# A decoder layer on 8 cores: the low parts of the weight blocks outside the attention are all computed by VectorE

## The chip, the cores and the metric

The kernel runs on the 8 cores of one Trainium2 chip. Each core computes 128 of the 1024 rows of the output and reads all weights itself; the cores do not talk to each other. A time is the device time of the slowest core in microseconds (us). Of the kernel before, three runs gave 524.32, 543.94 and 522.11 us, median 524.32; its profiled execution took 528.53 us.

## The reference

One decoder layer, float32, SEQ = D_MODEL = 1024:

```python
h = _rmsnorm(x, g_pre_mix)
z = h @ w_in                      # queries, keys, values, gates, merge logits
y_a = _nsa(...)                   # sparse attention: compressed / selected / window branches, 16 heads
y_r = silu(g_r) * norm(_retention(q_r, k_r, v_r))
m_a, m_b = split(sigmoid(m_logit))
mix = (m_a * (y_a @ w_branch_a) + m_b * (y_r @ w_branch_b)) @ w_out
x = x + _rmsnorm(mix, g_post_mix)
h = _rmsnorm(x, g_pre_ffn)
f = (silu(h @ w_ffn_gate) * (h @ w_ffn_up)) @ w_ffn_down      # D_FF = 2816
x = x + _rmsnorm(f, g_post_ffn)
```

## The kernel before

**Split products.** Nearly every float32 product is made of three matmuls on split operands (`matmul3`, lines 325 to 327): hi·hi, lo·hi and hi·lo, where hi is the operand rounded to the type `float32r` and lo the rest. The weights lie in memory as blocks of 128 x 2048 float32 (1 MB). For each block SyncE issues the load (`load_sp`, line 274), ScalarE copies it to hi (`split_act`, line 278), and a third engine computes lo = raw - hi: VectorE (`split_dve`, line 321) or GpSimd (`split_pool`, line 301; in halves `half_split_pool`, line 308). The list `POOL_SPLITS` says which blocks are GpSimd's; TensorE waits on one of two semaphores accordingly (`wait_split`). The hi and lo parts of a block share one slot. A slot is loaded again only when TensorE has multiplied the block that was in it; up to the attention 4 slots go round (`ring`), in the FFN 7 (`ring`, `late`, `last`).

**Stages.** In the first stage TensorE builds the keys, values and the retention state of all 8 row chunks. In the second it projects the queries of the own chunk (blocks B_QA to B_QA+3), the gate block, B_QR and B_VR, and turns keys for the attention. The third is the attention, with projections between its steps; the low parts of its blocks are halved between its engines as before. The fourth has the branch and output projections (blocks up to B_FFN) and then the FFN: blocks B_FFN to B_FFN+32. FFN step j multiplies two blocks of gate and up columns (24 matmuls of 512 columns), turns the hidden rows of step j-2 and multiplies one `w_ffn_down` block (`DOWN`, 12 matmuls of 512 columns) for step j-3. There are 11 steps; the down blocks are B_FFN+8, +11, ... +29 and the last three.

**Order.** Every engine has its own instruction list, written out by hand in the order of the code and executed in that order; semaphores tie them together. In the FFN, VectorE does per step: the low parts of its blocks (`ffn_splits`), then `ffn_hidden` (line 1702, waits for ScalarE's silu), then the low part of the turned hidden rows (`hidden_lo_dve`, line 1635), for which the down product waits. ScalarE does per step the hi copies of all three blocks, then silu (line 1608), then the hi part of the turned rows. Between the output projection and the FFN lies a norm: VectorE forms `x_mid_gained` (lines 1675 and 1681), TensorE turns it, VectorE computes its low part (line 1472) and `x_mid` (lines 1684 and 1688).

Of the kernel before, what the change touches and what calls it, by code (L numbers as in the profile page):

```python
# [44 lines left out]
B_KV, B_KR, B_KW, B_QA, B_GATE, B_QR, B_VR, B_FILL = 0, 2, 4, 5, 9, 10, 12, 16  # L45
# [4 lines left out]
B_WO, B_FFN = B_WA + 4, B_WA + 8  # L50
# [6 lines left out]
B_W1 = NB  # L57

ATT_SPLITS = range(B_FILL + 4, B_WA + 3)
POOL_SPLITS = [B_QA + 2, B_FILL + 1, B_FILL + 2, B_FILL + 3, *ATT_SPLITS, B_FFN + 2, *DOWN[:-3]]  # L60
WHOLE = (B_WO, B_WO + 1)
BLOCK_WIDTH = {b: KC * 48 if b == B_GATE else BLOCK for b in range(NB)}

# [30 lines left out]
def layer(nc, xt_d, x_d, w_d, const_d, rope_d, pad_d, gain_d, out_d):  # L94
    with ExitStack() as ctx:
# [860 lines left out]
            nc.vector.bn_stats(bst[:, h, :], ret[:, h, :]).then_inc(bn, 1)  # L956

        def stage2_dve(dve):
            split_dve(dve, B_QA + 1)
            split_dve(dve, B_QA + 3)  # L960
            split_dve(dve, B_GATE)
            turned_keys_dve(dve, T_KS0)
            turned_cmp_dve(dve, T_KC0)
            turned_cmp_dve(dve, T_VC0)
# [98 lines left out]
            nc.gpsimd.tensor_tensor(flat, flat, glog[:], ALU.mult).then_inc(r_y, 1)  # L1063

        def stage2_pool(pool):
            split_pool(pool, B_QA + 2)
            pool.wait_ge(qa_out, 1)
            rope_pool(pool, qrow[:, 0:HALF], qt[:], const[:, C_ROPEA:C_ROPEA + 96], 8, 32, q_roped)

# [579 lines left out]
        def stage4_dve(dve):  # L1649
# [29 lines left out]
            rows_dve(dve, 4)  # L1679
            dve.wait_ge(o_nrm, 1)  # L1680
            nc.vector.tensor_tensor(h2[:, half(1)], ps[:, 5, :], xg[:, half(1)], ALU.add).then_inc(h_row, 1)
            split_dve(dve, B_FFN + 1)
            for g in range(2):
                nc.vector.scalar_tensor_tensor(out=x2[:, half(g)], in0=ps[:, 6 + g, :], scalar=tot[:, 5:6],
                                               in1=gain[:, 0, half(g)], op0=ALU.mult, op1=ALU.mult).then_inc(o_nrm, 1)
# [35 lines left out]
        def stage4_pool(pool):  # L1721
            pool.wait_ge(m_sig, 1)
            pool.wait_ge(pv_done, PV_GROUPS)
            nc.gpsimd.tensor_tensor(tb[:], ret[:].rearrange("p h e -> p (h e)"), mlog[:, D:2 * D], ALU.mult).then_inc(b_out, 1)
            pool.dma_start(gain[:, 1, :], gain_d[:, 1, :]).then_inc(late_loaded, 16)
            pool.dma_start(xown[:], x_d[OWN * P:S, :]).then_inc(late_loaded, 16)
            pool.dma_start(gain[:, 0, :], gain_d[:, 0, :]).then_inc(mid_loaded, 16)
            pool.wait_ge(late_loaded, 32)
            nc.gpsimd.tensor_tensor(xg[:], xown[:], gain[:, 1, :], ALU.mult).then_inc(x_gained, 1)
            pool.wait_ge(x_gained, 1)  # L1730
            pool.wait_ge(mid_loaded, 16)
            nc.gpsimd.tensor_tensor(gain[:, 1, :], gain[:, 1, :], gain[:, 0, :], ALU.mult).then_inc(x_gained, 1)
            pool.dma_start(gain[:, 2, :], gain_d[:, 2, :]).then_inc(end_loaded, 16)
            for b in POOL_SPLITS:
                if b > B_WO:
                    split_pool(pool, b)


        @block.sync
# [147 lines left out]
```

## Time and profile before

| | |
|---|---|
| median of the runs | 524.32 us |
| profiled execution | 528.53 us |
| span of its slowest core | 526.7 us |
| TensorE busy (matmul) | 479.7 us, 91% |
| VectorE busy | 369.1 us, 70% |
| ScalarE busy | 295.7 us, 56% |
| GpSimd busy | 291.7 us, 55% |
| low parts by VectorE, line 321 | x28 in the ring slots, mean 3075 ns |
| low parts by GpSimd, line 301 | x10 in the ring slots, mean 5088 ns |

The span is the time from the first to the last instruction of a core; 1.8 us of the execution's time lie around it. Busy shares are averages over stages with different limits. PEclk is the clock granted to TensorE as a part of full speed. In the trace's rows, the brackets give how long an engine sat idle before an instruction and what it waited for. A duration of a matmul row is the time from its start to its modelled end; matmuls overlap.

### The profile page before, as it was taken

What the parts mean: (1) busy time and instruction counts of PE and PEld (TensorE: products, weight loads), DVE (VectorE), ACT (ScalarE), POOL (GpSimd) and SP (SyncE); (2) the same over time, 40 slices, a digit from 0 to 9 for tenths busy, and PEclk for the clock granted to TensorE, in tenths of its full rate; (3) what the DMA queues carried; (4) which work ended last, traced back from release to release, by engine and by line L of the source; (5) the groups of instructions that cost most, each with busy time, mean ns of one, the idle gap of its engine ahead of it and who ended that gap; (6) DMA issues with size and microseconds to landing.
All of it is one profiled execution on the core that took longest, in us unless ns stands there. A gap on an engine that the chain in (4) does not pass through costs nothing.

```text
span 526.7 us, 6766 instructions; the slowest of 8 cores (516.7 to 526.7 us)
## 1 busy us (share of the span) xinstructions
PE 479.7 (91%) x2461; PEld 402.1 (76%) x2461; DVE 369.1 (70%) x524; ACT 295.7 (56%) x474; POOL 291.7 (55%) x234
## 2 busy tenths in 40 slices
PE   0898999999999997989959899999799799999995
PEld 0676888888887897968858788888675587888884
DVE  2537839536529893877878786877667989987563
ACT  3454343333244763658857477667556597666632
POOL 1366435734538289086769768668945324663510
PEclk9999999999999897999989899999999888888887
DMA  7946221021062899224422234262879999999921
GB/s 223 327 162 193 82 80 66 15 81 40 1 235 98 261 280 314 89 83 157 161 80 83 80 93 148 81 213 108 269 237 323 342 325 330 323 315 329 317 84 40
DMA packets 15329, 93.08 MB, mean 177 GB/s; under 512 B 1984, under 2 KB 2112, under 8 KB 5824
## 3 DMA queue, kind: packets, MB, share of 16 engines
q1 hardware_dynamic: 13824, 86.57, 49.2%
q0 software_dynamic: 1472, 6.07, 4.5%
q8 instruction: 20, 0.33, 0.3%
q14 instruction: 13, 0.11, 0.1%
HBM read 90.25 MB, written 0.52 MB: 172 GB/s over the span
## 4 chain that ended last, share of the span: by engine, by line
PE 58%; DVE 14%; ACT 9%; DMA 8%; issue 5%; POOL 3%; SPq 1%; DVEq 0%; ACTq 0%; POOLq 0%
PE ps L325 16%; PE ps L327 16%; PE ps L326 16%; DMA w_raw_ring<-weights 4%; DMA x_T_raw<-x_T 3%; DVE w_lo_ring L321 3%; ACT w_hi_ring L278 2%; PE ps L1200 2%; PE ps L706 2%; PE ps L1182 2%; DVE probs_T_lo_even L1260 2%; DVE neg_max L1356 2%; DVE w_hi_ring L290 1%; PE ps L1489 1%; POOL w_lo_ring L301 1%
## 5 line engine op out<-in xcount | busy, mean ns | idle before, releaser
L321 DVE TENSOR_TENSOR w_lo_ring<-w_raw_ring,w_hi_ring 128x2048 fp32r<-128x2048 f32 (+1 forms) x28 | 85.6, 3075 | 11.1 <-ACT w_hi_ring L278 10.8
L278 ACT ACTIVATE w_hi_ring<-w_raw_ring 128x2048 fp32r<-128x2048 f32 (+1 forms) x38 | 70.9, 1877 | 22.6 <-DMA w_raw_ring<-weights 22.5
L301 POOL TENSOR_TENSOR w_lo_ring<-w_raw_ring,w_hi_ring 128x2048 fp32r<-128x2048 f32 x10 | 50.8, 5088 | 52.4 <-ACT w_hi_ring L278 52.4
L308 POOL TENSOR_TENSOR w_lo_ring<-w_raw_ring,w_hi_ring 128x1024 fp32r<-128x1024 f32 x30 | 72.2, 2419 | 1.4 <-ACT w_hi_ring L284 1.3
L325 PE MATMUL ps<-w_hi_ring,x_T_hi_odd 128*128 128x512 f32 (+2 forms) x172 | 64.8, 377 | 5.1 <-DVE w_lo_ring L321 3.5
L326 PE MATMUL ps<-w_hi_ring,x_T_lo_odd 128*128 128x512 f32 (+2 forms) x172 | 63.3, 368 | 0.0
L327 PE MATMUL ps<-w_lo_ring,x_T_hi_odd 128*128 128x512 f32 (+2 forms) x172 | 63.3, 368 | 0.0
L517 DVE SCALAR_TENSOR_TENSOR ret_state_pre<-ps,const_table,ret_state_pre 128x512 f32<-128x512 f32 x48 | 33.0, 750 | 26.5 <-PE ps L327 26.5
L1381 POOL TENSOR_TENSOR probs_win_cmp<-probs_win_cmp,row_weight 128x640 f32<-128x640 f32 (+1 forms) x32 | 25.1, 806 | 32.2 <-DVE row_weight L1372 32.2
L325 PEld LDWEIGHTS ps<-w_hi_ring,x_T_hi_odd 128*128 128x128 f32 x172 | 32.9, 192 | 11.3 <-issue 4.3
L325 PE MATMUL ps<-w_hi_ring,rows_T_hi 128*128 128x512 f32 x88 | 37.8, 430 | 2.0 <-DVE rows_T_lo L1472 1.4
L325 PE MATMUL ps<-w_hi_ring,x_T_hi_even 128*128 128x512 f32 x64 | 26.0, 406 | 13.9 <-DVE w_lo_ring L532 12.1
L327 PEld LDWEIGHTS ps<-w_lo_ring,x_T_hi_odd 128*128 128x128 f32 x172 | 32.8, 191 | 5.6
L326 PE MATMUL ps<-w_hi_ring,rows_T_lo 128*128 128x512 f32 x88 | 36.8, 418 | 0.0
L327 PE MATMUL ps<-w_lo_ring,rows_T_hi 128*128 128x512 f32 x88 | 36.7, 418 | 0.0
L326 PEld LDWEIGHTS ps<-w_hi_ring,x_T_lo_odd 128*128 128x128 f32 x172 | 32.9, 191 | 4.2
L1260 DVE TENSOR_TENSOR probs_T_lo_even<-ps,probs_T_hi_even 128x512 fp32r<-128x512 f32 x32 | 21.9, 686 | 17.2 <-ACT probs_T_hi_even L1254 17.1
L573 POOL TENSOR_TENSOR rope_part<-k_rows,rope_tables 128x128 f32<-128x128 f32 x8 | 3.7, 460 | 51.3 <-ACT k_rows L456 51.3
L591 POOL TENSOR_TENSOR x_T_raw<-x_T_raw,const_table 128x1024 f32<-128x1024 f32 (+1 forms) x9 | 17.5, 1941 | 19.7 <-DMA x_T_raw<-x_T 19.7
L1254 ACT ACTIVATE probs_T_hi_even<-ps 128x512 fp32r<-128x512 f32 x32 | 18.9, 600 | 15.2 <-PE ps L1182 15.2
L1269 ACT ACTIVATE probs_sel<-ps,neg_max 128x1024 f32<-128x1024 f32 x16 | 17.9, 1120 | 16.9 <-DVE neg_max L1356 16.8
L325 PEld LDWEIGHTS ps<-w_hi_ring,x_T_hi_even 128*128 128x128 f32 x64 | 12.5, 196 | 17.3 <-issue 13.9
(338 smaller groups left out, 1431.7 us busy)
## 6 DMA issues: line engine op xcount, KB each, us to landing
w_raw_ring<-weights SPq DMA_DIRECT2D x52, 1024.0 KB, 7.1
w_raw_last<-weights SPq DMA_DIRECT2D x11, 1024.0 KB, 8.2
w_raw_late<-weights SPq DMA_DIRECT2D x6, 1024.0 KB, 7.5
x_rows<-x SPq DMA_DIRECT2D x8, 512.0 KB, 4.0
x_T_raw<-x_T SPq DMA_DIRECT2D x7, 512.0 KB, 5.0
w_raw_more<-weights SPq DMA_DIRECT2D x2, 1024.0 KB, 10.3
gain_rows<-gains POOLq DMA_DIRECT2D x3, 512.0 KB, 10.2
rope_tables<-rope SPq DMA_DIRECT2D x1, 1152.0 KB, 19.9
```

The source lines that it names most:

```text
L278: nc.scalar.activation(split_of(b)[0], raw_of(b), ACT.Copy).then_inc(block_hi, 1)
L301: nc.gpsimd.tensor_tensor(lo, raw_of(b), hi.bitcast(F32), ALU.subtract).then_inc(block_lo_pool, 1)
L308: done = nc.gpsimd.tensor_tensor(lo[:, at], raw_of(b)[:, at], hi[:, at].bitcast(F32), ALU.subtract)
L321: nc.vector.tensor_tensor(lo, raw_of(b), hi.bitcast(F32), ALU.subtract).then_inc(block_lo, 1)
L325: nc.tensor.matmul(out, xh_, wh_, start=first, stop=False)
L326: nc.tensor.matmul(out, xl_, wh_, start=False, stop=False)
L327: return nc.tensor.matmul(out, xh_, wl_, start=False, stop=last)
L517: nc.vector.scalar_tensor_tensor(out=G[:, f, :], in0=ps[:, 5 + i % 3, :], scalar=g, in1=G[:, f, :], op0=ALU.mult, op1=ALU.add).then_inc(g_ ...
L1254: nc.scalar.activation(pth[u % 2][:, s % 2, 0:w], ps[:, T_BANK + s % 2, 0:w], ACT.Copy).then_inc(pt_hi, 1)
L1260: nc.vector.tensor_tensor(ptl[u % 2][:, s % 2, 0:w], ps[:, T_BANK + s % 2, 0:w], pth[u % 2][:, s % 2, 0:w].bitcast(F32), ALU.subtract).the ...
L1269: nc.scalar.activation(out, src, ACT.Exp, bias=nm[:, p % 2, b:b + 1], accum_out=ls[:, p % 2, b:b + 1]).then_inc(att_exp, 1)
L1381: done = nc.gpsimd.tensor_tensor(x, x, w, ALU.mult)
```

## The change

`POOL_SPLITS` loses ten blocks: B_QA+2 in the second stage, B_FFN+2, and the eight down blocks B_FFN+8, +11, ... +29. VectorE takes each at the place that its number gives it. In the second stage it does the four blocks B_QA+1 to B_GATE in a row; B_FFN+2 follows B_FFN+1 ahead of `x_mid`; each down block is done by `ffn_splits` of its step, which leaves out only the blocks in `POOL_SPLITS`. GpSimd keeps all else, the blocks within the attention too. No load, matmul, slot or ScalarE instruction is touched.

```diff
@@ -57,7 +57,7 @@
 ATT_SPLITS = range(B_FILL + 4, B_WA + 3)
-POOL_SPLITS = [B_QA + 2, B_FILL + 1, B_FILL + 2, B_FILL + 3, *ATT_SPLITS, B_FFN + 2, *DOWN[:-3]]
+POOL_SPLITS = [B_FILL + 1, B_FILL + 2, B_FILL + 3, *ATT_SPLITS]
@@ -956,9 +956,8 @@
         def stage2_dve(dve):
-            split_dve(dve, B_QA + 1)
-            split_dve(dve, B_QA + 3)
-            split_dve(dve, B_GATE)
+            for b in range(B_QA + 1, B_GATE + 1):
+                split_dve(dve, b)
             turned_keys_dve(dve, T_KS0)
@@ -1063,7 +1062,6 @@
         def stage2_pool(pool):
-            split_pool(pool, B_QA + 2)
             pool.wait_ge(qa_out, 1)
@@ -1679,7 +1677,7 @@
             nc.vector.tensor_tensor(h2[:, half(1)], ps[:, 5, :], xg[:, half(1)], ALU.add).then_inc(h_row, 1)
-            split_dve(dve, B_FFN + 1)
+            splits((B_FFN + 1, B_FFN + 2))
             for g in range(2):
@@ -1731,9 +1729,6 @@
             pool.dma_start(gain[:, 2, :], gain_d[:, 2, :]).then_inc(end_loaded, 16)
-            for b in POOL_SPLITS:
-                if b > B_WO:
-                    split_pool(pool, b)
```

VectorE's list at the start of the FFN, before (line 321 is the low part of a block; `x_mid` at lines 1684 and 1688; line 1472 the low part of the turned rows, for which B_FFN+2 to +5 wait):

```order
L1681 TENSOR_TENSOR x_mid_gained<-ps,x_own_gained 128x512 [waits o_normed]
L321 TENSOR_TENSOR w_lo_ring<-w_raw_ring,w_hi_ring 128x2048 [waits block_hi]
L1684 SCALAR_TENSOR_TENSOR x_mid<-ps,row_stats,gain_rows 128x512 x2
L1688 TENSOR_TENSOR x_mid<-x_mid,x_own 128x512 [waits o_normed] x2
L1472 TENSOR_TENSOR rows_T_lo<-ps,rows_T_hi 128x512 [waits rows_T_hi]
L321 TENSOR_TENSOR w_lo_late<-w_raw_late,w_hi_late 128x2048 [waits block_hi]
```

And now (lines 1682, 1686 and 1470 are the same three operations):

```order
L1679 TENSOR_TENSOR x_mid_gained<-ps,x_own_gained 128x512 [waits o_normed]
L321 TENSOR_TENSOR w_lo_ring<-w_raw_ring,w_hi_ring 128x2048 [waits block_hi] x2
L1682 SCALAR_TENSOR_TENSOR x_mid<-ps,row_stats,gain_rows 128x512 x2
L1686 TENSOR_TENSOR x_mid<-x_mid,x_own 128x512 [waits o_normed] x2
L1470 TENSOR_TENSOR rows_T_lo<-ps,rows_T_hi 128x512 [waits rows_T_hi]
L321 TENSOR_TENSOR w_lo_late<-w_raw_late,w_hi_late 128x2048 [waits block_hi]
```

The split of B_FFN+2 now stands between that of B_FFN+1 and `x_mid`.

VectorE's list in the FFN steps 1 to 3, before (`w_lo_ring`, `w_lo_late`, `w_lo_last` are the slots of the low parts):

```order
L1702 SCALAR_TENSOR_TENSOR ffn_hidden<-ps,row_stats,silu_gate 128x256 [waits f_silu]
L321 TENSOR_TENSOR w_lo_ring<-w_raw_ring,w_hi_ring 128x2048 [waits block_hi]
L1702 SCALAR_TENSOR_TENSOR ffn_hidden<-ps,row_stats,silu_gate 128x256 [waits f_turned,f_silu]
L1635 TENSOR_TENSOR ffn_hidden_T_lo<-ps,ffn_hidden_T_hi 128x256 [waits f_hi]
L321 TENSOR_TENSOR w_lo_late<-w_raw_late,w_hi_late 128x2048 [waits block_hi]
L1702 SCALAR_TENSOR_TENSOR ffn_hidden<-ps,row_stats,silu_gate 128x256 [waits f_turned,f_silu]
L1635 TENSOR_TENSOR ffn_hidden_T_lo<-ps,ffn_hidden_T_hi 128x256 [waits f_hi]
```

And now:

```order
L1700 SCALAR_TENSOR_TENSOR ffn_hidden<-ps,row_stats,silu_gate 128x256 [waits f_silu]
L321 TENSOR_TENSOR w_lo_ring<-w_raw_ring,w_hi_ring 128x2048 [waits block_hi] x2
L1700 SCALAR_TENSOR_TENSOR ffn_hidden<-ps,row_stats,silu_gate 128x256 [waits f_turned,f_silu]
L1633 TENSOR_TENSOR ffn_hidden_T_lo<-ps,ffn_hidden_T_hi 128x256 [waits f_hi]
L321 TENSOR_TENSOR w_lo_late<-w_raw_late,w_hi_late 128x2048 [waits block_hi]
L321 TENSOR_TENSOR w_lo_last<-w_raw_last,w_hi_last 128x2048 [waits block_hi]
L1700 SCALAR_TENSOR_TENSOR ffn_hidden<-ps,row_stats,silu_gate 128x256 [waits f_turned,f_silu]
L1633 TENSOR_TENSOR ffn_hidden_T_lo<-ps,ffn_hidden_T_hi 128x256 [waits f_hi]
```

One more split, that of the step's down block, stands ahead of `ffn_hidden` and of the low part of the turned rows.

## Rows read from the trace of the kernel before

**Rows 1.** The spans view: span and mean granted clock of each core

```profile
core 0: 520.9 us, clock 0.973
core 1: 516.7 us, clock 0.982
...
core 4: 526.6 us, clock 0.940
core 5: 526.7 us, clock 0.944
```

**Rows 2.** Busy time by stretch, core 5: engine (instructions), PEclk, DMA share, GB/s

```profile
413.00:430.00 17.00, 16.38 (x66) 12.90 (x66) 16.67 (x14) 11.57 (x12) 1.50 (x1) 0.89 0.99 338
```

**Rows 3.** The same, core 4, from the first FFN block on

```profile
413.00:430.00 17.00, 17.00 (x66) 13.75 (x66) 16.67 (x15) 11.79 (x12) 1.85 (x1) 0.82 0.99 331
430.00:460.00 30.00, 30.00 (x120) 24.85 (x119) 25.75 (x15) 21.66 (x19) 16.31 (x4) 0.81 1.00 327
```

**Rows 4.** The same, core 0

```profile
460.00:490.00 30.00, 27.35 (x121) 21.67 (x120) 30.00 (x16) 20.34 (x16) 15.25 (x4) 1.00 1.00 326
```

**Rows 5.** Timeline, ScalarE, core 5: start, us, operation; two successive FFN steps

```profile
487.97 0.48 ACT L1608 ACTIVATE silu_gate<-ps,row_stats 128x256 f32<-128x256 f32 x1 [0.92 <-PE ps L327]
...
497.68 0.48 ACT L1608 ACTIVATE silu_gate<-ps,row_stats 128x256 f32<-128x256 f32 x1 [0.46 <-PE ps L327]
```

**Rows 6.** Timeline, VectorE, core 0: one FFN step

```profile
474.21 0.47 DVE L1702 SCALAR_TENSOR_TENSOR ffn_hidden<-ps,row_stats,silu_gate 128x256 f32<-128x256 f32 x1
...
474.94 8.91 DVE L321 TENSOR_TENSOR w_lo_ring<-w_raw_ring,w_hi_ring 128x2048 fp32r<-128x2048 f32 x2
483.77 0.47 DVE L1702 SCALAR_TENSOR_TENSOR ffn_hidden<-ps,row_stats,silu_gate 128x256 f32<-128x256 f32 x1
```

**Rows 7.** The view of line 321, core 5: durations min/median/max ns, first and last start

```profile
L321 DVE TENSOR_TENSOR w_lo_ring<-w_raw_ring,w_hi_ring x28: 1125/2293/6672, 16.0 to 500.4; 128x2048 fp32r<-128x2048 f32 x27, 128x384 fp32r<-128x384 f32 x1
```

**Rows 8.** Timeline, VectorE, core 5: start of the FFN

```profile
411.61 5.03 DVE L321 TENSOR_TENSOR w_lo_ring<-w_raw_ring,w_hi_ring 128x2048 fp32r<-128x2048 f32 x1
416.57 1.40 DVE L1684 SCALAR_TENSOR_TENSOR x_mid<-ps,row_stats,gain_rows 128x512 f32<-128x512 f32 x2
...
433.48 5.00 DVE L321 TENSOR_TENSOR w_lo_ring<-w_raw_ring,w_hi_ring 128x2048 fp32r<-128x2048 f32 x1 [1.28 <-ACT w_hi_ring L278]
```

**Rows 9.** Timeline, GpSimd, core 5: start of the FFN

```profile
409.93 4.57 POOL L301 TENSOR_TENSOR w_lo_ring<-w_raw_ring,w_hi_ring 128x2048 fp32r<-128x2048 f32 x1 [2.60 <-ACT w_hi_ring L278]
431.73 4.60 POOL L301 TENSOR_TENSOR w_lo_ring<-w_raw_ring,w_hi_ring 128x2048 fp32r<-128x2048 f32 x1 [17.23 <-ACT w_hi_ring L278]
```

**Rows 10.** Timeline, TensorE, core 5: its two waits after the first FFN block

```profile
416.79 0.47 PE L325 MATMUL ps<-w_hi_ring,rows_T_hi 128*128 128x512 f32 x1 [0.60 <-DVE w_lo_ring L321]
...
439.26 0.55 PE L325 MATMUL ps<-w_hi_ring,ffn_hidden_T_hi 128*128 128x512 f32 x1 [0.73 <-DVE ffn_hidden_T_lo L1635]
```

**Rows 11.** Timeline, TensorE, core 4: its waits in the second stage

```profile
165.94 0.47 PE L325 MATMUL ps<-w_hi_ring,x_T_hi_odd 128*128 128x512 f32 x1 [0.20 <-POOL w_lo_ring L301]
...
176.12 0.47 PE L325 MATMUL ps<-w_hi_ring,x_T_hi_odd 128*128 128x512 f32 x1 [0.49 <-DVE w_lo_ring L321]
...
182.71 0.36 PE L325 MATMUL ps<-w_hi_ring,x_T_hi_odd 128*128 128x256 f32 x1 [0.42 <-DVE w_lo_ring L321]
```

**Rows 12.** Timeline, GpSimd, core 4, second stage

```profile
159.15 6.64 POOL L301 TENSOR_TENSOR w_lo_ring<-w_raw_ring,w_hi_ring 128x2048 fp32r<-128x2048 f32 x1
167.84 0.74 POOL L573 TENSOR_TENSOR q_rope_part<-q_rows,const_table 128x256 f32<-128x256 f32 x1 [2.05 <-ACT q_rows L876]
```

**Rows 13.** Timeline, VectorE, core 4, second stage

```profile
180.27 2.29 DVE L321 TENSOR_TENSOR w_lo_ring<-w_raw_ring,w_hi_ring 128x2048 fp32r<-128x2048 f32 x1 [0.41 <-ACT w_hi_ring L278]
```

**Rows 14.** Timeline, VectorE, core 4: start of the FFN

```profile
413.02 3.98 DVE L321 TENSOR_TENSOR w_lo_ring<-w_raw_ring,w_hi_ring 128x2048 fp32r<-128x2048 f32 x1
...
419.45 0.68 DVE L1472 TENSOR_TENSOR rows_T_lo<-ps,rows_T_hi 128x512 fp32r<-128x512 f32 x1
```

**Rows 15.** Timeline, TensorE, core 4: first matmul of block B_FFN+2

```profile
421.02 0.39 PE L325 MATMUL ps<-w_hi_ring,rows_T_hi 128*128 128x512 f32 x1
```

## The prediction

> **What bounds the kernel now.** I read the spans of the cores first, then busy time by stretch in the last 110 us, where nine of the ten moved splits lie, and last the timelines around the moved instructions. The time is that of the slowest core. In the profiled execution that is core 5 with core 4 only 0.1 us behind; core 0 is 5.8 us and core 1 10.0 us shorter [rows 1]. So a gain counts only as far as both cores 4 and 5 have it, and what cores 0 and 1 gain or lose counts for nothing until it is more than 5.8 us.
>
> In the FFN the cores are in two conditions. On core 4 TensorE is busy for 30.00 of 30 us, at a granted clock of 0.81 of its 2.4 GHz level [rows 3], and core 5 behaves like it. Its silus of two successive steps start at 487.97 and 497.68 us: a step takes 9.71 us, and it is TensorE's own work [rows 5]. On core 0 the clock is 1.00 (the 2.4 GHz level), yet TensorE is busy for 27.35 us only, and VectorE for 30.00 [rows 4]. There VectorE sets the step: its `ffn_hidden` starts at 474.21 and again at 483.77, 9.56 us later, and in between two splits take 8.91 us [rows 6]. Alone they would take 2 x 2.29: the median of a split is 2.293 us, the longest 6.672 [rows 7]. The long ones lie beside a split of GpSimd: that of B_FFN+1 took 5.03 us [rows 8] while GpSimd's, of 4.57 us, ran from 409.93 [rows 9].
>
> So VectorE and GpSimd hold each other up, and on two cores this sets the pace. On the cores that set the time it doesn't: TensorE at the lower clock needs 9.71 us where the two splitting engines need 9.56.
>
> **The change, part by part.** All sums are against the profiled execution, 528.53 us (span 526.7 and 1.8 around it), which is 4.2 us above the median of the runs, 524.32.
>
> *VectorE's load.* It takes ten more splits, at 2.29 us 23 us more. It loses the waiting beside GpSimd's. Per FFN step it had 8.91 us of splits and 0.73 of small operations (474.21 to 474.94) on core 0 [rows 6]; now it has three splits alone, 3 x 2.29 + 0.73 = 7.6 us. That is under both 9.56 and 9.71, so VectorE does not become the bound. GpSimd has nothing left in this stage once its gain rows are done, and nothing in the program waits for its end.
>
> *A down block ahead of `ffn_hidden`.* The step's third split now stands before `ffn_hidden` and before the low part of the turned rows. ScalarE makes the hi parts of all three blocks before silu anyway, so this adds at most one split, 2.3 us, behind silu. TensorE needs `ffn_hidden` two steps after its silu and the low part one step after, 9.71 us. Cost nothing; if the step's own reserve of 9.71 - 7.6 = 2.1 us were gone, it would be up to 2.3 us once.
>
> *Start of the FFN, core 5.* Before, TensorE waited 0.60 us for the split of B_FFN+1, and later 0.73 us for the low part of the first hidden rows [rows 10]. The split of B_FFN+1 now takes 2.29 instead of 5.03: the 0.60 goes. Next late is the low part of the turned rows, for which B_FFN+2 waits: `x_mid` came at 416.57 [rows 8], and comes now at 411.61 + 2 x 2.29 = 416.2. So 0.4 of the 0.60 is kept. The 0.73 came from a split of 5.00 at 433.48, beside GpSimd's at 431.73 [rows 8, 9]. Now the down block's split starts when its hi part is there, about when GpSimd's did, 431.7, and the other ends at 431.7 + 2 x 2.29 = 436.3 instead of 438.5. The 0.73 goes whole. Core 5: 0.4 + 0.73 = 1.1 us less.
>
> *Start of the FFN, core 4.* Here TensorE never waits for a split: it is busy for 17.00 of 17 and 30.00 of 30 us [rows 3]. Its split of B_FFN+1 took 3.98 us and the low part of the turned rows began at 419.45 [rows 14]. With two splits, of 4.6 us together, it begins 0.6 us later and ends, after its 0.68, at 420.7; TensorE begins B_FFN+2 at 421.02 [rows 15], so 0.3 us of cover is left and the cost is nothing. Without that cover it would be up to 0.6 us. The gain here is nothing too.
>
> *Second stage.* TensorE on core 4 waited 0.20 us for GpSimd's split of B_QA+2, then 0.49 and 0.42 us for splits of VectorE [rows 11]. GpSimd's took 6.64 us [rows 12]; VectorE's, right behind that of B_QA+1, ends some 2.4 us earlier. The 0.20 goes. VectorE then has all four done some 2.8 us earlier and the 0.49 goes also. But the 0.42 belongs to a split that itself began only when ScalarE's copy came, 0.41 us after VectorE was free [rows 13], and that copy hangs on a load that starts when TensorE frees a slot. That wait therefore grows by what was gained ahead of it, except for the 0.20 by which the slot is freed sooner. Nearest rows bound the gain between 0 and 0.20 + 0.49 + 0.42 = 1.1 us; I take 0.3, near the low end, because of the copy. GpSimd's rope work, next in its queue, waited 2.05 us for ScalarE [rows 12]: it starts no sooner. No DMA is moved past in either place, so only loads move, with TensorE.
>
> *Sum.* Core 5: -1.1 - 0.3 = -1.4, to 525.3. Core 4: -0.3, to 526.3. Core 4 is then the slowest and the span shrinks by **0.4 us**: 528.1 in this execution's terms, **523.9 us** against the median.
>
> **The rivals.**
>
> *All slow cores gain (E).* In another execution the slowest core may be one with core 5's waits. Then the gain is 1.4 us: 522.9. For it: these waits are on the slowest core here [rows 10]. Against it: core 4 ties with it without them.
>
> *The clock stays up (B).* With GpSimd idle and no stretched splits the granted clock might stay at 1.00 on all cores, as it did on core 0 [rows 4]. For it: the lower clock appears in a stretch in which all engines and the DMA are at work (DMA share 1.00) [rows 3]. Against it: nothing that the chip has to compute is less, and the cores with 0.81 are those with the least waiting. TensorE's step would be at best 0.81 x 9.71 = 7.9 us, but three blocks of 1.05 MB at the 331 GB/s of that stretch take 9.5 us, so the loads would then bound the step. Measured ends are the spans of cores 0 and 1, 5.8 and 10.0 us shorter [rows 1]; I take 7.5: 516.8.
>
> *The clock falls sooner (C), the case on the other side.* The removed waits are what kept cores 0 and 1 at 1.00. If TensorE with fewer gaps is granted 0.81 from the first FFN block on, where core 5's mean from 413 to 430 was 0.89 [rows 2], these 17 us become 17 x 0.89/0.81 = 18.7, 1.7 us longer: 524.3 - 0.4 + 1.7 = 525.6. It decides once the fall comes 2 us sooner, since each us of full clock lost costs 1/0.81 - 1 = 0.23 and the gain is 0.4. If 45 us more of full-clock work fell under it, it would cost 10.5 us further, the far end. For it: core 0 against core 5. Against it: core 4, without those waits, runs at 0.81 already, and it is one of the two cores that set the time. By *TensorE: Matmul & The Clock Gate* of the Trainium skill (section on the HAM clock gate, the peak-current limiter) a whole die is taken to 13/16 of 2.4 GHz once a third core on it runs dense matmuls. This trace agrees on the value, 0.81, and not on the whole die: the cores of one die differ, as core 0 shows. By that rule the clock could not stay up, (B) would be out, and the time would be that of the forecast, 523.9.
>
> *VectorE becomes the bound (D).* Against it the 7.6 us per step; for it that every split now waits for the copy of a block just landed. If each step lost its reserve and 0.3 us more on the ten steps, 3 us: 526.9.
>
> **How the numbers follow.** Forecast 0.50, E 0.17, B 0.12, C 0.15, D 0.03, and 0.03 for a run-to-run difference beyond all. The likeliest gives 523.9. Two of the runs before differ by 2.2 us, so 1.5 us either way belongs to any case. The range takes in the forecast, E, C without its far end, and the upper part of B: **518.5 to 527.5 us**, about 0.2 left out. About 2% is what a measurement can tell from no change, 10.5 us here: faster than 513.8 needs B at better than its far end, 0.03; slower than 534.8 needs C's far end, 0.03; within, 0.94.
>
> **What would show it.** In the profile after: no full-size split on GpSimd outside the attention; VectorE's splits in the last 100 us near 2.29 us each, and VectorE's busy share of an FFN stretch about 7.6/9.7, under 80%; TensorE with 30.00 of 30 us and a step of 9.71 us where the clock is 0.81; no wait of TensorE for a split after the first FFN block. Cores 0 and 1 may change either way: to about 9.4 us per step where the clock stays at 1.00, to 9.71 where it falls. The prediction is wrong if the slowest core's clock in the FFN is not 0.81, if its step is not 9.71, or if a wait longer than 0.5 us appears in the second stage where the four splits now stand in a row.

## The result, and the profile after

The changed kernel took 521.93 us (median of 22 runs, 519.92 to 563.95), the kernel before beside it 525.33 us (22 runs, 522.01 to 543.94). The ratio is **0.9926**, 95% interval 0.9904 to 0.9948; runs disturbed on one die are left out of it. By that ratio it is 3.9 us less, by the medians 3.4: a small gain that is certain, and under the 2% mark. The forecast was 523.9 us, a gain of 0.4. The time lies in the predicted range, but the step that named the slowest cores' bound did not hold.

The profiled execution of the changed kernel took 521.07 us. The spans view (us from first to last instruction, mean granted clock):

```profile
core 0: 516.7 us, clock 0.970
core 1: 517.6 us, clock 0.976
core 2: 513.5 us, clock 0.981
core 3: 513.3 us, clock 0.973
core 4: 513.8 us, clock 0.982
core 5: 519.3 us, clock 0.976
core 6: 509.6 us, clock 0.989
core 7: 515.7 us, clock 0.970
```

Before, cores 4 and 5 had mean clocks of 0.940 and 0.944 [rows 1]; now no core is under 0.970. Busy time by stretch, cores 0 and 5 (columns as in [rows 2]: busy us of TensorE, its weight load, VectorE, ScalarE, GpSimd, then PEclk, DMA share, GB/s):

```profile
430.00:460.00 30.00, 29.78 (x135) 24.29 (x134) 26.59 (x19) 22.30 (x21) 0.00 (x0) 1.00 0.99 338
460.00:490.00 30.00, 29.50 (x133) 23.73 (x132) 24.89 (x19) 20.78 (x16) 0.00 (x0) 1.00 1.00 341
```

```profile
430.00:460.00 30.00, 29.57 (x135) 24.10 (x134) 27.96 (x20) 23.36 (x21) 0.00 (x0) 1.00 1.00 335
460.00:490.00 30.00, 30.00 (x136) 24.55 (x135) 24.25 (x17) 21.47 (x18) 0.00 (x0) 1.00 1.00 344
```

The clock is 1.00 on core 5, where cores 4 and 5 had 0.81 before [rows 3]. On core 0, which had 1.00 before too, TensorE is busy for 29.50 us where it was for 27.35 [rows 4]. VectorE, 30.00 of 30 before, has gaps, GpSimd is silent, and the DMA share stays at 0.99 to 1.00, now with 335 to 344 GB/s. The rows of VectorE and then ScalarE on core 0, over one FFN step:

```profile
460.85 0.48 DVE L1700 SCALAR_TENSOR_TENSOR ffn_hidden<-ps,row_stats,silu_gate 128x256 f32<-128x256 f32 x1
461.25 0.41 DVE L1633 TENSOR_TENSOR ffn_hidden_T_lo<-ps,ffn_hidden_T_hi 128x256 fp32r<-128x256 f32 x1
461.64 2.29 DVE L321 TENSOR_TENSOR w_lo_last<-w_raw_last,w_hi_last 128x2048 fp32r<-128x2048 f32 x1
465.09 2.29 DVE L321 TENSOR_TENSOR w_lo_last<-w_raw_last,w_hi_last 128x2048 fp32r<-128x2048 f32 x1 [1.16 <-ACT w_hi_last L278]
467.88 2.29 DVE L321 TENSOR_TENSOR w_lo_ring<-w_raw_ring,w_hi_ring 128x2048 fp32r<-128x2048 f32 x1 [0.50 <-ACT w_hi_ring L278]
470.09 0.48 DVE L1700 SCALAR_TENSOR_TENSOR ffn_hidden<-ps,row_stats,silu_gate 128x256 f32<-128x256 f32 x1
```

```profile
459.68 1.92 ACT L278 ACTIVATE w_hi_last<-w_raw_last 128x2048 fp32r<-128x2048 f32 x1 [0.44 <-DMA w_raw_last<-weights]
463.14 1.92 ACT L278 ACTIVATE w_hi_last<-w_raw_last 128x2048 fp32r<-128x2048 f32 x1 [1.54 <-DMA w_raw_last<-weights]
465.93 1.92 ACT L278 ACTIVATE w_hi_ring<-w_raw_ring 128x2048 fp32r<-128x2048 f32 x1 [0.87 <-DMA w_raw_ring<-weights]
467.75 0.46 ACT L1606 ACTIVATE silu_gate<-ps,row_stats 128x256 f32<-128x256 f32 x1
```

`ffn_hidden` starts at 460.85 and 470.09, 9.24 us apart; [rows 6] had 9.56. Each of the three splits takes 2.29 us. The last two wait for ScalarE's copy, and each copy waits for a block's DMA. Between silu 5 and silu 9 the mean step is 9.33 us here, 9.55 on core 0 before. Three blocks of 1.05 MB at 338 GB/s are 9.3 us: **the loads set the step of the splits and the silu**.

What this did to TensorE shows in its own rows. On core 0 of the kernel before it waited for a split once in every step from 445.76 to 483.99 us, 9.56 us apart (core 1 had three such waits):

```profile
445.76 0.47 PE L325 MATMUL ps<-w_hi_late,rows_T_hi 128*128 128x512 f32 x1 [0.77 <-DVE w_lo_late L321]
...
455.32 0.47 PE L325 MATMUL ps<-w_hi_ring,rows_T_hi 128*128 128x512 f32 x1 [0.88 <-DVE w_lo_ring L321]
...
464.88 0.47 PE L325 MATMUL ps<-w_hi_ring,rows_T_hi 128*128 128x512 f32 x1 [0.88 <-DVE w_lo_ring L321]
...
474.44 0.47 PE L325 MATMUL ps<-w_hi_last,rows_T_hi 128*128 128x512 f32 x1 [0.89 <-DVE w_lo_last L321]
```

In the same stretch of the changed kernel core 0's TensorE waits for no split, nor do the loads hold it yet. From one transpose of hidden rows to the next it takes 8.4 us, its own work, while the blocks come every 9.3:

```profile
446.33 0.38 PE L1518 MATMUL ps<-const_table,ffn_hidden 128*128 128x128 f32 x2
454.74 0.38 PE L1518 MATMUL ps<-const_table,ffn_hidden 128*128 128x128 f32 x2
```

It can do so because it began the FFN with blocks in hand: it lags behind the splits, and catches up with them. Only near the end, from 476 us on the earliest core and from 501 on the latest, does TensorE wait again, and its steps grow, to 9.26 us on core 0 and to as much as 10.09 on core 7. There the loads reach it, most often through the low part of the hidden rows, which stands behind the down block's split in VectorE's order:

```profile
486.50 2.29 DVE L321 TENSOR_TENSOR w_lo_last<-w_raw_last,w_hi_last 128x2048 fp32r<-128x2048 f32 x1 [0.76 <-ACT w_hi_last L278]
488.71 0.48 DVE L1700 SCALAR_TENSOR_TENSOR ffn_hidden<-ps,row_stats,silu_gate 128x256 f32<-128x256 f32 x1
489.10 0.42 DVE L1633 TENSOR_TENSOR ffn_hidden_T_lo<-ps,ffn_hidden_T_hi 128x256 fp32r<-128x256 f32 x1
```

```profile
489.57 0.50 PE L325 MATMUL ps<-w_hi_last,ffn_hidden_T_hi 128*128 128x512 f32 x1 [0.50 <-DVE ffn_hidden_T_lo L1633]
```

From TensorE's first FFN matmul to its last matmul ("the FFN" from here on), the cores at clock 1.00 took 103.8 and 101.9 us before (cores 0 and 1) and 97.6 to 99.6 now (all eight). The cores at 0.81 took 108.5 to 109.8 us before (cores 2 to 7).

At the start of the FFN, TensorE's waits on core 5:

```profile
416.11 0.68 PE L325 MATMUL ps<-w_hi_ring,rows_T_hi 128*128 128x512 f32 x1 [1.41 <-DVE rows_T_lo L1470]
...
424.23 0.50 PE L325 MATMUL ps<-w_hi_ring,rows_T_hi 128*128 128x512 f32 x1 [0.32 <-DVE rows_T_lo L1470]
```

The wait of 0.60 us for a split [rows 10] is gone; in its place is one of 0.32 for the low part of the turned rows (0.55 on core 4). The wait of 0.73 for the first down product [rows 10] is 0.43 now, at 441.79. At clock 1.00 that last wait was 1.92 and 2.36 us before (cores 0 and 1); on all cores of the changed kernel it is 0.47 or less. In the second stage core 4 waits twice for a split, where it waited at 161.41 (0.65 us) and three times more before [rows 11]:

```profile
162.31 0.50 PE L325 MATMUL ps<-w_hi_ring,x_T_hi_odd 128*128 128x512 f32 x1 [0.64 <-DVE w_lo_ring L321]
...
183.87 0.35 PE L325 MATMUL ps<-w_hi_ring,x_T_hi_odd 128*128 128x256 f32 x1 [0.21 <-DVE w_lo_ring L321]
```

Over all eight cores, such waits between 156 and 192 us sum to 14.5 us before and 12.5 us after, 0.25 us less per core. The FFN begins no sooner: at 410.7 us in the mean of the cores in both executions, spread over 4 us before and over 10 after. Core 5, the slowest now, began it last, at 416.1.

### The profile page after: what moved, and what is told of

It reads as the page before. It is cut to its first block, busy times and chain, and to the rows that moved or that the text cites. A ratio compares the mean times of both kernels' runs of the same rounds, so it can differ in the third digit from the quotient of the medians.

```text
span 519.3 us, 6766 instructions; the slowest of 8 cores (509.6 to 519.3 us)
## 1 busy us (share of the span) xinstructions
PE 469.1 (90%) x2461; PEld 392.1 (76%) x2461; DVE 367.5 (71%) x534; ACT 295.4 (57%) x474; POOL 237.9 (46%) x224
## 3 DMA queue, kind: packets, MB, share of 16 engines
q0 software_dynamic: 1472, 6.07, 4.3%
## 4 chain that ended last, share of the span: by engine, by line
PE 53%; DVE 19%; ACT 10%; DMA 8%; issue 6%; POOL 3%; SPq 1%; DVEq 0%; ACTq 0%; POOLq 0%
PE ps L325 14%; PE ps L327 14%; PE ps L326 14%; DMA w_raw_ring<-weights 7%; DVE w_lo_ring L321 5%; ACT w_hi_ring L278 3%; PE ps L1198 2%; PE ps L1180 2%; DVE neg_max L1354 2%; PE ps L706 2%; DVE w_hi_ring L290 2%; DVE probs_T_lo_even L1258 2%; PE ps L1487 1%; DVE probs_T_lo_odd L1258 1%; DMA x_rows<-x 1%
## 5 line engine op out<-in xcount | busy, mean ns | idle before, releaser
L321 DVE TENSOR_TENSOR w_lo_ring<-w_raw_ring,w_hi_ring 128x2048 fp32r<-128x2048 f32 (+1 forms) x35 | 84.5, 2428 | 12.7 <-ACT w_hi_ring L278 12.6
L325 PE MATMUL ps<-w_hi_ring,rows_T_hi 128*128 128x512 f32 x88 | 36.5, 415 | 1.7 <-DVE rows_T_lo L1470 1.7
L326 PE MATMUL ps<-w_hi_ring,rows_T_lo 128*128 128x512 f32 x88 | 35.6, 404 | 0.0
L327 PE MATMUL ps<-w_lo_ring,rows_T_hi 128*128 128x512 f32 x88 | 35.4, 403 | 0.0
L325 PEld LDWEIGHTS ps<-w_hi_ring,x_T_hi_even 128*128 128x128 f32 x64 | 12.5, 196 | 19.3 <-issue 14.0
L326 PE MATMUL ps<-w_hi_ring,x_T_lo_even 128*128 128x512 f32 x64 | 25.7, 401 | 0.0
L327 PE MATMUL ps<-w_lo_ring,x_T_hi_even 128*128 128x512 f32 x64 | 25.6, 401 | 0.0
```

Source lines behind the costliest of these rows:

```text
L321: nc.vector.tensor_tensor(lo, raw_of(b), hi.bitcast(F32), ALU.subtract).then_inc(block_lo, 1)
L325: nc.tensor.matmul(out, xh_, wh_, start=first, stop=False)
L326: nc.tensor.matmul(out, xl_, wh_, start=False, stop=False)
L327: return nc.tensor.matmul(out, xh_, wl_, start=False, stop=last)
```

## The experiments

Why was no core at 0.81 in the FFN? The theories (their letters are not those of the rivals): **G**, GpSimd's work in the FFN brings the lower clock, by its being busy (G1) or by its and VectorE's holding each other up (G2); **P**, pairs of cores fall to 0.81 whatever the splits do, and the gain is that of the cores at 1.00; **C**, the clock of the one execution was chance; **D**, a TensorE that waits now and then keeps its clock up. All diffs are against the changed kernel. Eleven of the twelve runs were made on one chip (number 9), the last on another (number 5). The number of the chip of the runs shown so far is not on record; it is called the first chip below. On chip 9 most differences in time to the kernel before are within what cores at the lower clock add, and the readings rest on rows of cores with equal clock.

### GpSimd beside VectorE: with reads and with writes alone

GpSimd gets one subtraction of 128x2048 from memory it only reads, into a tile nobody uses, for each of the eight down blocks:

```diff
...
+            for b in DOWN[:-3]:
+                wait_hi(pool, b)
+                nc.gpsimd.tensor_tensor(mlog[:], gain[:, 0:2, :].rearrange("p g n -> p (g n)"),
+                                        gain[:, 1:3, :].rearrange("p g n -> p (g n)"), ALU.subtract).then_inc(idle_work, 1)
...
```

> The changed kernel, and GpSimd does eight subtractions of 128x2048 that nobody uses, each when the hi part of a down block is ready, as the removed splits were; it reads gain rows and writes a tile that is dead by then. If work of GpSimd beside the others brings the lower clock back (theory G), cores show 0.81 in the FFN again, the splits of VectorE are stretched to 4 to 6.7 us, and the time is that of the kernel before, about 1.007 of the changed one, 525. If the clock had another cause (theory P: the place of the splits in the order, or chance C), the clock stays at 1.00; the stretched splits alone then cost what they cost on cores 0 and 1 before, a step of 9.56 us, some 3 us, 524.

Measured: 543.66 us (540.05 to 575.51), before 527.03. The FFN took 118 to 122 us. Core 4:

```profile
430.00:460.00 30.00, 24.11 (x99) 19.16 (x98) 30.00 (x15) 17.49 (x15) 17.57 (x4) 0.89 0.87 280
```

```profile
L321 DVE TENSOR_TENSOR w_lo_ring<-w_raw_ring,w_hi_ring x35: 545/2286/6712, 15.2 to 512.1; 128x2048 fp32r<-128x2048 f32 x34, 128x384 fp32r<-128x384 f32 x1
```

VectorE is full, the loads fall to 280 GB/s, and its longest split takes 6.71 us. Cores 2 and 3 were at 0.81 for most of the FFN (means 0.83 and 0.85). The 524 to 525 us that were expected are missed by 19: they came from a step of 9.56 us, in which VectorE has two splits beside GpSimd's one, and here it has three. `ffn_hidden` starts 11.03 to 11.76 us apart in the steady steps of core 4. The second kernel has three memsets of the same tile in place of the subtraction, some 5.6 us of GpSimd per down block:

```diff
...
+                for r in range(3):
+                    nc.gpsimd.memset(mlog[:], 1.0 + r).then_inc(idle_work, 1)
...
```

> As pool_reads, but GpSimd's work is three memsets of 128x2048 per down block: it writes and reads nothing. Theory G1 (it is GpSimd's activity as such): clock 0.81 again on some cores. Theory G2 (it is the mutual blocking of the two engines, by which VectorE's splits are stretched): no stretching, clock 1.00 and the time of the changed kernel, ratio to before 0.993.

Measured: 527.92 us (524.18 to 532.45), before 527.03. Core 4:

```profile
430.00:460.00 30.00, 30.00 (x136) 24.44 (x135) 26.61 (x19) 21.49 (x19) 20.36 (x12) 1.00 1.00 341
```

```profile
L321 DVE TENSOR_TENSOR w_lo_ring<-w_raw_ring,w_hi_ring x17: 2280/2291/2293, 411.7 to 495.4; 128x2048 fp32r<-128x2048 f32 x17
```

GpSimd is busy for 20.36 of 30 us, more than with its splits before (16.31, [rows 3]), and no split of VectorE is longer than 2.293 us. Cores 0, 1 and 4 to 7 took 97.0 to 98.6 us for the FFN, no more than without the memsets. Cores 2 and 3 were at 0.81 and took 108.7 and 107.9. The expectation would read this as G1; but the changed kernel without the memsets has such cores too (below), so it decides nothing on the clock. What the two runs do show is what the stretched splits come from: the change takes away GpSimd's reading beside VectorE's splits, and its being busy does not matter to them. The Trainium skill says so in *SBUF — State Buffer* (Who interferes with whom): a VectorE instruction with two SBUF inputs contends with a GpSimd instruction that reads SBUF, not with one that only writes it. These two runs agree, with 6.71 and 2.293 us as the longest split.

### VectorE's own room

One more subtraction of 128x2048 on VectorE in each of steps 2 to 9, so four per step in place of three:

```diff
+                if 1 < j < FCH - 1:
...
+                    nc.vector.tensor_tensor(mlog[:], gain[:, 0:2, :].rearrange("p g n -> p (g n)"),
+                                            gain[:, 1:3, :].rearrange("p g n -> p (g n)"), ALU.subtract).then_inc(idle_work, 1)
...
```

> The changed kernel with GpSimd idle in the FFN and one more subtraction of 128x2048 on VectorE in each of eight FFN steps (not used): VectorE needs 7.6 + 2.3 = 9.9 us per step and becomes the bound, so TensorE waits as it did on cores 0 and 1 before. If waiting TensorE keeps the clock up (theory D), clock 1.00, steps of 9.9 us: some 4 us over the changed kernel, ratio to before about 1.00. Theory G expects the same clock. If a fully busy VectorE draws the clock down: 0.81 on several cores.

Measured: 528.31 us (527.14 to 563.82), before 527.03. Every core's FFN took 105.1 us, at a clock of 0.89 to 1.00 between 430 and 460 us. Core 4:

```profile
430.00:460.00 30.00, 27.64 (x123) 22.36 (x123) 29.89 (x20) 21.11 (x18) 0.00 (x0) 1.00 0.99 330
460.00:490.00 30.00, 27.13 (x120) 21.73 (x119) 29.89 (x19) 20.98 (x16) 0.00 (x0) 1.00 0.99 341
```

`ffn_hidden` starts 9.65 us apart in the steady steps. By the working of the prediction, four splits and the small operations are 4 x 2.29 + 0.73 = 9.9 us, 0.25 more than a full VectorE shows. This bears out the 7.6 us for three, as a little too much, and shows where VectorE's room ends.

### The loads

Of the eight down blocks only half is loaded and split; the products still run over the whole slot, so half of these blocks' product is computed from data that is not its own. First from the changed kernel:

```diff
-BLOCK_WIDTH = {b: KC * 48 if b == B_GATE else BLOCK for b in range(NB)}
+BLOCK_WIDTH = {b: KC * 48 if b == B_GATE else BLOCK // 2 if b in DOWN[:-3] else BLOCK for b in range(NB)}
```

> The changed kernel, of the eight down blocks only the first 1024 of 2048 columns are loaded and split (the rest of the slot keeps what was there), so the FFN loads 12% less. If the loads bound the FFN at clock 1.00 in the changed kernel (DMA share 1.00 at 338 GB/s), it shortens from 98.5 to 95 or 96 us on such cores, to TensorE's own time. If TensorE is the bound already: 98.5 stays. On cores at 0.81 nothing changes, 108.

Measured: 523.19 us (516.91 to 528.29, three runs), before 531.16. The profiled run, with all cores up, was the 516.91. Core 4:

```profile
430.00:460.00 30.00, 30.00 (x137) 24.71 (x136) 25.04 (x23) 20.69 (x21) 0.00 (x0) 1.00 1.00 306
460.00:490.00 30.00, 30.00 (x137) 24.69 (x137) 24.42 (x19) 20.33 (x19) 0.00 (x0) 1.00 0.96 310
```

TensorE is full at clock 1.00 on every core, and the FFN takes 95.5 to 96.1 us on all of them. That is TensorE's own time at this clock, and it speaks against D: without gaps the clock stayed up on all eight cores. The changed kernel, 98.7 in the mean on the first chip and 98.0 on chip 9, is 2 to 3 us above it, and halving eight of the 33 loads takes that away. The same edit in the kernel before:

> The kernel before, with its splits shared as they were, in which only half of each of the down blocks is loaded and split (the half left out is a part of the product that is computed on stale data). In the changed kernel this took the FFN of cores at 1.00 from 97.6-99.6 to 95.5-96.1 us. If the loads bound the kernel before too, its 101.9-103.8 us fall by the same 2 to 3 us and no more. If the two splitting engines bound it, each with the other's waiting, the halved splits of GpSimd take half of the blocking away and it falls further, to 96-97 us. If neither, it stays.

Measured: 528.03 us (515.36 to 557.93), before 529.83; ratio 0.9786 (0.9573 to 0.9999), unclear. Cores 0 and 1 were at 0.81 (109.5 us); the six others took 95.6 to 96.7 us. Core 4:

```profile
430.00:460.00 30.00, 29.94 (x136) 24.42 (x135) 21.84 (x16) 18.60 (x17) 8.97 (x4) 1.00 0.99 279
```

Here the halved splits take VectorE down to 21.84 of 30 us, and the FFN becomes 96: the second of the expected cases. The run halves loads and splits together; that more than the loads was at work follows from the size of the fall. The 101.9 and 103.8 us of the first trace are at the high end: with `s2only` and `first_only` below, which have the down blocks on GpSimd too, sixteen cores at 1.00 took 99.5 to 103.8 us, 101.2 in the mean. So before, the two splitting engines held TensorE up by 4 to 8 us in the FFN, 5.5 in the mean; now the loads do, by 1 to 4 (2.4 in the mean of 30 cores at 1.00 in four traces of the changed kernel). The gain is the difference, about 3 us. More than half of it lies at one place: the wait for the low part of the first hidden rows is 1.3 to 2.4 us on each of those sixteen cores, and 0.47 or less in the changed kernel.

### Which part of the change

Four kernels have a part of it each; what is listed here stays with GpSimd, in the instruction lists too. `ffnonly` leaves the second stage as it was:

```diff
-POOL_SPLITS = [B_FILL + 1, B_FILL + 2, B_FILL + 3, *ATT_SPLITS]
+POOL_SPLITS = [B_QA + 2, B_FILL + 1, B_FILL + 2, B_FILL + 3, *ATT_SPLITS]
```

> The change in the FFN alone (nine blocks), B_QA+2 stays with GpSimd. All theories on the clock expect 1.00 in the FFN and nearly all of the gain: ratio 0.993 to 0.994. If the second stage held a part of it, 0.995 or more.

`downs_only` moves the down blocks alone:

```diff
+POOL_SPLITS = [B_QA + 2, B_FILL + 1, B_FILL + 2, B_FILL + 3, *ATT_SPLITS, B_FFN + 2]
```

> Only the eight down blocks moved to VectorE. At clock 1.00 the FFN should take 98 to 99 us as in the changed kernel, not the 102 to 104 of the kernel before, since VectorE's step falls from 9.56 to 7.6 us; on cores at 0.81 108 to 109. Time as that of the changed kernel in the same call within 0.5 us.

`s2only` moves the split of the second stage alone:

```diff
+POOL_SPLITS = [B_FILL + 1, B_FILL + 2, B_FILL + 3, *ATT_SPLITS, B_FFN + 2, *DOWN[:-3]]
```

> The second stage's split alone moved; GpSimd keeps the nine of the FFN. The forecast's term for it: 0.3 us, ratio 0.999 to 1.000. No theory on the clock expects a change of it.

`first_only` moves that of B_FFN+2 alone:

```diff
+POOL_SPLITS = [B_QA + 2, B_FILL + 1, B_FILL + 2, B_FILL + 3, *ATT_SPLITS, *DOWN[:-3]]
```

> Only the split of B_FFN+2 goes to VectorE; GpSimd keeps that of the second stage and the down blocks. By my prediction's step for the start of the FFN: TensorE's 0.60 us wait for the split of B_FFN+1 goes where it stood, the step of cores at 1.00 stays VectorE's 9.56 us, FFN 102 to 104 us there and 108 to 110 on fallen cores: the kernel before within 0.5 us. If removing GpSimd's split there changed the clock, the fallen cores would be at 1.00.

Since fallen pairs of cores cover everything in the time of the slowest core, the table compares cores of mean clock 0.96 or more, over all runs: their mean span, and their FFN in the profiled run. The spans scatter by 3 us from core to core, so a mean over 20 is good to about 0.7.

| kernel | time, us (before) | mean span of cores that stayed up | FFN at 1.00 |
|---|---|---|---|
| before, chip 9, three sets | 527.03, 531.16, 529.83 | 516.7, 515.8, 516.8 | 101.9 to 103.8 (trace of the first chip) |
| s2only | 527.57 (531.16) | 515.7 | 99.5 to 103.7 |
| first_only | 527.63 (529.83) | 516.6 | 99.9 to 102.3 |
| downs_only | 528.73 (531.16) | 514.1 | 97.1 to 99.0 |
| ffnonly | 529.28 (527.03) | 514.0 | 97.8 to 99.1 |
| the change, chip 9, twice | 528.63 (531.16), 526.55 (529.83) | 512.9, 513.3 | 97.4 to 99.1 |

The down blocks bring the FFN's gain whole. What is left for the second stage is 514.0 - 513.1 = 0.9 us with the FFN moved and 0.1 without it: not told apart from nothing, nor from the 0.3 of the prediction. `first_only` tests the start of the FFN. On its core 5 TensorE waits no longer for the split of B_FFN+1, and waits 0.33 us for the low part of the turned rows (0.30 to 0.59 on the five cores that wait there):

```profile
419.84 0.50 PE L325 MATMUL ps<-w_hi_ring,rows_T_hi 128*128 128x512 f32 x1 [0.33 <-DVE rows_T_lo L1472]
```

### The changed kernel again, three times

> The changed kernel once more, beside the kernel before on the same chip, to see each core's clock in both. Theory G (GpSimd's splits bring the lower clock): no core at 0.81 in the FFN, ratio 0.993. Theory P (pairs of cores of a chip fall to 0.81 whatever the splits do): cores 0/1 or 2/3 at 0.81 here as in the kernel before, an FFN of 108 us there against 98.5 on the others, and a ratio of 0.997 to 1.00, since only the waits of about 1 us go.

Measured: 528.63 us (526.30 to 533.94, 4 runs), before 531.16. Here cores 0 and 1 fell in the FFN, and the others did not. Core 0, then core 2:

```profile
160.00:180.00 20.00, 19.12 (x107) 15.90 (x106) 18.68 (x22) 11.50 (x15) 4.01 (x4) 1.00 0.69 217
...
430.00:460.00 30.00, 30.00 (x120) 24.90 (x119) 26.34 (x21) 21.69 (x19) 0.00 (x0) 0.81 0.98 328
460.00:490.00 30.00, 30.00 (x119) 24.88 (x118) 23.66 (x16) 19.26 (x15) 0.00 (x0) 0.81 0.97 326
```

```profile
430.00:460.00 30.00, 29.57 (x135) 24.06 (x133) 27.17 (x20) 21.99 (x19) 0.00 (x0) 1.00 1.00 342
```

At 0.81 TensorE is full, with no wait in the steps, the step is 9.72 us, and the FFN takes 108.8 and 107.9 us, against 108.5 to 109.8 before. That is what the prediction said of such a core.

> The changed kernel, unaltered, once more. If the change itself keeps the clock up (GpSimd's activity brings the lower clock), its cores show 1.00 in the FFN while runs of the kernel before beside it show lower means on several cores: ratio about 0.99. If the fall to 0.81 comes by pairs of cores whatever GpSimd does, both kernels show the same pairs with a lower mean clock in their runs, the FFN of the fallen cores takes 108 to 109 us and that of the others 97 to 99.5 (before 101.9 to 104), and the slowest core is a fallen one in both: ratio 0.995 to 1.00.

Measured: 526.55 us (518.58 to 529.83, 6 runs), before 529.83 (17 runs); ratio 0.9888 (0.9704 to 1.0071), unclear. Cores 2 and 3 fell early here and were up again by the FFN. Core 2:

```profile
160.00:180.00 20.00, 19.52 (x94) 16.88 (x93) 18.21 (x21) 11.37 (x14) 4.00 (x4) 0.76 0.57 196
340.00:360.00 20.00, 20.00 (x129) 17.20 (x129) 17.25 (x41) 14.43 (x31) 15.58 (x14) 1.00 0.45 159
430.00:460.00 30.00, 30.00 (x136) 24.47 (x135) 27.01 (x20) 22.41 (x21) 0.00 (x0) 1.00 0.99 339
```

In the profiled runs of the changed kernel and of its parts every fall was of one of these two kinds: from about 160 to 320 us, or from the FFN's first blocks to the end. The two cores of a pair (0 and 1, 2 and 3, ...) fell together each time. With a fall of the first kind the FFN itself ran at 1.00.

> The changed kernel unaltered, for the count of falls alone. So far, on this chip, a pair of cores (0 and 1, or 2 and 3) had a mean clock under 0.96 in 56 of 60 cases with the kernel before and in 13 of 20 with the changed one, and the pairs of cores 4 to 7 never. If the change makes the fall rarer, well under nine in ten of the pairs fall here while the runs of the kernel before beside it stay near all; if the difference was chance, both stay alike, near all. On cores that did not fall the mean span is 3 us shorter than before under either.

Measured, on chip 5: **518.35 us** (516.59 to 520.08, 6 runs), before 526.48 (521.64 to 533.50, 11 runs); ratio 0.9875 (0.9828 to 0.9922). No pair of cores fell in the changed kernel. The count of pairs with a mean clock under 0.96:

| | kernel before | changed kernel |
|---|---|---|
| chip 9, cores 0 to 3 | 56 of 60 | 13 of 20 |
| chip 5, cores 0 to 3 | 10 of 22 | 0 of 12 |
| both, cores 4 to 7 | 0 of 82 | 0 of 32 |
| first chip, all cores | 3 of 4 (the profiled run alone) | 3 of 88 |

On chip 5 the fall costs what the 0.81 rows say: of the kernel before, the two runs with no fallen pair took 521.64 and 521.92 us, the eight with a fall on one or both pairs (without the 533.50) 525.12 to 528.18. Cores that stayed up gained 4.7 us there (517.4 to 512.7), and 2.9 and 3.5 on chip 9. Of the 8.1 us between the medians on chip 5, 3.4 lie between runs without a fall (521.64 and 521.92 against 518.35); the rest is that none of the changed kernel's six runs had one.

So P holds for what a fall is and costs, and C in that it varies from run to run. Of G a weaker form stands: the change does not prevent the fall, but falls were rarer with it on both chips. Which part makes them rarer, and whether by G1 or G2, stays open: on chip 9, of the pairs of cores 0 to 3, fell 10 of 12 with `first_only`, 7 of 8 with `downs_only`, 6 of 8 with `s2only`, 9 of 12 with `ffnonly`, 8 of 12 with the memsets, 9 of 10 with the subtractions on GpSimd, 5 of 8 with those on VectorE, and 12 of 20 and 2 of 6 with the halved loads in the kernel before and the changed one. How often pairs fell differs more between chips than between kernels. Nor do runs within one set count as independent.

## Why the prediction was right or wrong

*VectorE's load, 7.6 us per step.* Right. The splits take 2.29 us each, and the kernel with a fourth subtraction per step fills VectorE. The sign that went with it, a busy share under 80%, did not hold: VectorE is busy for 24.25 to 27.96 of 30 us, 81 to 93%, since the steps are shorter than the 9.7 us of that sum and the splits run ahead of TensorE.

*The down block ahead of `ffn_hidden` costs nothing.* Right on cores at 0.81: the two of `after_again` have no wait in the steps. At 1.00 TensorE has no new wait for it up to about 476 us, and then, where the loads reach it, waits of 0.2 to 0.8 us for the low part of the hidden rows, and on four cores of 0.17 to 0.64 us for a split, though no wait for a split was said to be left. Halving the down blocks' loads removes all of these. Whether `ffn_hidden` ahead of the down block's split would spare a part of them was not tried.

*Start of the FFN.* Right in kind, and too large: on core 5, 0.60 became 0.32 where 0.2 was said to remain, and the 0.73, which was to go whole, became 0.43. That is 0.6 us in place of 1.1. This core was at 0.81 in the FFN before and is at 1.00 now; on the cores at 0.81 in `after_again` the second wait is gone. Core 4, which was to have no wait, has 0.55, at 1.00 too. It shows in no total, since the start of the FFN varies by several us from core to core.

*Second stage, 0.3 us.* Its size agrees with the waits, 0.25 us per core, and so does its course: the wait for GpSimd's split (0.16 to 0.21 on all eight cores) is gone, the next nearly so, and the last one, which hangs on a load, grew (5.8 to 6.6 us in the sum of the cores). That last one runs from nothing to almost 2 us from core to core in either kernel, so the agreement may be chance, and the sign of being wrong that was set at 0.5 us would have gone off for the kernel before as well. The spans can't confirm the term.

*Core 4 is then the slowest, TensorE-bound at 0.81 with 9.71 us.* **This is the step that failed.** The mechanism was right for a core at 0.81: 9.72 us a step, 108.8 us for the FFN, a gain of 1 us or less. But in the profiled run of the changed kernel no core was at 0.81 in the FFN: the first sign that the prediction had set for being wrong. All eight were in the condition of core 0, where the splitting engines' 9.56 us had been the bound, and I had written that core off because it was 5.8 us shorter. What those cores gained was the wait for stretched splits, and the loads took a part of it back: 101.2 us of FFN became 98.1 in the mean. The slip was one of sampling: "all sums are against the profiled execution", which stood 4.2 us above the median. The text noted that and moved on. It is the size of what a fall costs: on chip 5, runs with a fall took 3 to 7 us more than those without. Most runs behind the median of before, then, were probably not slowed in this way; their clocks were not recorded on the first chip, so this is argued, not shown. What speaks for it is that the medians there lie 3.4 us apart, as the runs without a fall do on chip 5. That the measured time still lies in the range is luck: the range had been drawn to take in the rivals too, and the forecast gain of 0.4 us is about a ninth of the measured one.

*Rival B, the clock stays up and the loads bound the step at 9.5 us.* Its mechanism comes nearest to what the profile shows, at 9.3 us and 335 to 344 GB/s where 331 was taken. But the loads hold TensorE only in the last part of the FFN, and TensorE's own step at 1.00 is 8.4 us, not the 7.9 that was scaled from 9.71. Nor is it shown that GpSimd's silence keeps the clock up. Its 516.8 us took the 7.5 us off the median, where the 7.5 had been read between cores of the profiled execution. Off that execution's 528.53 it gives 521.0, and the changed kernel's profiled execution took 521.07: the same slip of sampling. The closeness is luck in part, since the 7.5 was chosen between 5.8 and 10.0. By *HBM Reference* of the Trainium skill (Specifications) a core gets about 358 GB/s while both cores of a memory domain stream. The stretches of 30 us from 430 to 490 us with a DMA share of 0.99 or more stand at 331 to 348 in the four traces of the changed kernel, somewhat under it.

*Rival E.* It gave the nearest time, 522.9 us, for another reason than the one that acted.

*Rival C, the clock falls sooner.* Where a pair fell in the changed kernel's FFN, its FFN was not longer than before, and falls became rarer. Its price was too high as well: a step is 9.72 us at 0.81 and 8.41 at 1.00, so a us of full clock lost costs 0.16 us, not 0.23. By the rule of *TensorE: Matmul & The Clock Gate* of the Trainium skill (Part 1, the peak-current limiter) a third core with dense matmuls takes a whole die to 13/16. The value agrees, 0.81, but with the changed kernel cores 0 and 1 ran at 0.81 with cores 2 and 3 of the same die at 1.00 (`after_again`), and all eight cores stayed at 1.00 with TensorE busy for 30.00 of 30 us (the changed kernel with fewer loads). The measurement decides: here the fall goes by pairs of cores, and is not certain.

*Rival D, VectorE bound.* Not so; it takes a fourth split per step.

## What to carry to other kernels

When cores of one execution differ in granted clock, work the change out for each condition, and ask by the median which of them the usual run is in, before the slowest core of one trace is taken for the bound. A second engine that splits beside VectorE is no free help where both read: three splits on VectorE alone, 7.6 us, were less than two with a third on GpSimd, 9.56. Compare cores of equal clock to see a gain of 3 us that the slowest core's time covers. And when the loads are slower than the multiplying, see how many blocks are in hand at the start: they put off the loads' bound, here to the last part of the FFN.

## What was not expected of the hardware

- The lower clock comes to cores in pairs, 0.81 in both or in neither, in long stretches, and on chips 9 and 5 with the two kernels of this study only in cores 0 to 3, while the first chip had it in cores 2 to 7 in its first trace. One long run each of the kernels with extra subtractions (575.51 and 563.82 us) had a lower clock in cores 4 to 7 of chip 9 too. Chip 9 had it in 56 of 60 cases with the kernel before, chip 5 in 10 of 22.
- All eight cores held 1.00 with TensorE full: the changed kernel with fewer loads had 30.00 of 30 us for 60 us on each of them, and an FFN of 95.5 to 96.1 us on every core.
- GpSimd's reads (subtractions of 4.6 to 6.7 us, four of them within 30 us) took VectorE from 27.16 to 30.00 of 30 us on core 4 and put the kernel 16.6 us above the one before; 20.36 us of memsets in 30 us cost nothing that the cores at 1.00 show.
- At 1.00 TensorE drew on the blocks loaded ahead: it went on in steps of 8.4 us while blocks came every 9.3, and the loads held it only in the last part of the FFN.
